# Which engine multiplies a head's gated outputs by their inverse root mean square: GpSimd before, VectorE after

### What is the reference?

```python
def hgrn2_branch(x, s0, w_in, lb, gnorm, w_out):
    proj = x @ w_in                                           # (B, L, 4*E_A)
    q, f_logit, i_in, gate = jnp.split(proj, 4, axis=-1)
    ...
    o, s_new = hgrn2_recurrence(q, log_f, v, s0)
    o = o * lax.rsqrt(jnp.mean(jnp.square(o), axis=-1, keepdims=True) + LN_EPS)
    o = o * gnorm.astype(jnp.float32).reshape(N_HEADS_A, HEAD_V)
    o = o.reshape(bsz, seq_len, E_A).astype(x.dtype) * jax.nn.silu(gate)
    return o @ w_out, s_new.astype(s0.dtype)
```

### What was edited?

`normed` moves from the GpSimd program to the VectorE program; the operation and its operands stay the same. The semaphore that counts it is renamed from gOT to vOT, and every wait on it keeps its value. On VectorE the pair of head k-2 stands in `step` behind the states and sample work of head k-1, ahead of `gated` of head k-1. In `step_last` the pair of head 14 stands behind the second mask, and the pair of head 15 at the end.

```diff
@@ program_pe, program_act, gated and program_dve's tail: every wait on gOT becomes vOT
-                pe.wait_ge(S["gOT"], U - 1)
+                pe.wait_ge(S["vOT"], U - 1)
                 out_item("a", p, 0, 0, 14, 15)
                 out_item("a", p, 0, 1, 14, 15)
...
-                pe.wait_ge(S["gOT"], U + 1)
+                pe.wait_ge(S["vOT"], U + 1)
                 out_item("a", p, 0, 0, 15, 16)
...
@@ program_dve
+            def normed(U):
+                gi, b = U // 2, U % 2
+                h = gi % H
+                v.wait_ge(S["vbg"], U + 1)
+                v.tensor_tensor(out=OT[:, h, b * 512:(b + 1) * 512], in0=BG[b], in1=RS[b], op=ALU.mult)._wait_ge(
+                    S["arex"], U + 1).then_inc(S["vOT"], 1)
@@ program_dve, step
                 if rec_s:
                     smask(si)
                     spread(si)
+                if k > 1:
+                    normed(U - 2)
+                    normed(U - 1)
@@ program_dve, step_last
                 mask(U + 1)
+                normed(U - 2)
+                normed(U - 1)
                 if old_s:
                     sstate(so, 2)
...
                 if rec_s:
                     sgated(p, H - 1)
                     sstate(si, 0)
+                normed(U)
+                normed(U + 1)
@@ program_pool, step
                 carried(gi)
-                if k > 1:
-                    normed(2 * gi - 2)
-                    normed(2 * gi - 1)
@@ program_pool, step_last
-                normed(2 * gi - 2)
-                normed(2 * gi - 1)
                 carried(gi)
...
-                normed(2 * gi)
-                normed(2 * gi + 1)
```

More of the change, by code:

```diff
@@ L132 @@
     "vres vstt vag vn1 vn2 vuz vot vnorm vmo vms "
-    "gc gms gTb gT0 gsout ggin gOT gsOT gS0B gXm guz gng gGF  gcv "
+    "gc gms gTb gT0 gsout ggin vOT gsOT gS0B gXm guz gng gGF  gcv "
     "d_par d_wst d_wsm d_gb d_ll d_rr d_lng d_lnb d_sp"
@@ L623, in step_last @@
                     if TILES[p][n] == 4:
-                        pe.wait_ge(S["gOT"], U + 2)
+                        pe.wait_ge(S["vOT"], U + 2)
                     if TILES[p][n] == 8:
@@ L762, in rln @@
                 if U > 1:
-                    a.wait_ge(S["gOT"], U - 1)
+                    a.wait_ge(S["vOT"], U - 1)
                 a.activation(out=RS[U % 2], in_=bank(6 if U % 2 else 7), func=AF.Ln, scale=1.0 / 128.0,
@@ L1089, in gated @@
                 if U > 1:
-                    v.wait_ge(S["gOT"], U - 1)
+                    v.wait_ge(S["vOT"], U - 1)
                 v.scalar_tensor_tensor(out=BG[b], in0=bank(5 if b else 7), scalar=gnc[:, h:h + 1], in1=TG[U % 4], op0=ALU.mult, op1=ALU.mult)._wait_ge(
                     S["asq"], U + 1).then_inc(S["vbg"], 1)
+            def normed(U):
[4 more added lines that the diff above has]
+                    S["arex"], U + 1).then_inc(S["vOT"], 1)
             def sgated(p, h):
@@ L1314, in program_dve @@
                     if n == 0:
-                        v.wait_ge(S["gOT"], 2 * R)
+                        v.wait_ge(S["vOT"], 2 * R)
                         v.wait_ge(S["d_lng"], 16 * (2 * p + 1))
@@ L1410, in decays @@
                                 op=ALU.subtract)._wait_ge(S["vscan"], U + 1).then_inc(S["ggin"], 1)
[L1412 to L1417, removed]
             def snormed(p, h):
```

### What does the profiler show before the change?

One profiled execution on the slowest core, in us unless ns is written; L12 is line 12 of the kernel. 1 busy time (PEld: TensorE's weight loads), 2 busy tenths in 40 slices (PEclk: granted clock), 3 DMA queues, 4 the chain that ended last, 5 costly groups with the idle time before them and its releaser, 6 DMA issues.

```text
span 1256.4 us, 25393 instructions; the slowest of 8 cores (1247.5 to 1256.4 us)
## 1 busy us (share of the span) xinstructions
PE 1200.2 (96%) x8992; PEld 666.7 (53%) x9136; DVE 832.3 (66%) x1468; ACT 734.2 (58%) x1404; POOL 630.2 (50%) x747
## 2 busy tenths in 40 slices
PE   4999999899999999999999999999999999999997
PEld 2655656566544445444465665666654444544443
DVE  3567767677687168636577778877769625883487
ACT  3678778688623357531368888988842435763300
POOL 4366755656621546662026676566660265566500
PEclk9999999999999999999999999999999999999999
DMA  9488887667666950399547988776567595008612
GB/s 206 69 137 167 164 158 139 121 129 165 149 158 143 143 92 2 48 143 157 155 110 140 161 146 156 165 165 152 118 144 177 117 143 92 2 1 121 116 67 76
DMA packets 103529, 157.41 MB, mean 125 GB/s; under 512 B 66288, under 2 KB 68336, under 8 KB 103408
## 3 DMA queue, kind: packets, MB, share of 16 engines
q0 software_dynamic: 22640, 78.80, 39.3%
q1 hardware_dynamic: 80768, 76.98, 24.5%
HBM read 192.73 MB, written 27.00 MB: 175 GB/s over the span
## 4 chain that ended last, share of the span: by engine, by line
PE 80%; DMA 6%; DVE 4%; ACT 3%; issue 3%; POOL 2%; SPq 0%; another core or an unknown queue 0%; DVEq 0%; ACTq 0%; POOLq 0%
PE PS L303 80%; DMA ARENA<-xp 2%; DMA XT<-ARENA 2%; POOL ARENA L1453 1%; DMA ARENA<-s 1%; ACT L683 1%; DMA WH<-wia 1%; DMA ARENA<-ARENA 1%; ACT ARENA L724 0%; ACT ARENA L759 0%; DVE ARENA L1028 0%; DVE ARENA L1091 0%; SPq L1734 0%; DVE ARENA L1130 0%; DVE ARENA L1133 0%
## 5 line engine op out<-in xcount | busy, mean ns | idle before, releaser
L303 PE MATMUL PS<-XT,WH 128*128 128x512 bf16 x2492 | 578.7, 381 | 10.5 <-issue 4.6
L303 PEld LDWEIGHTS PS<-XT,WH 128*128 128x128 bf16 x2560 | 241.7, 98 | 275.8 <-issue 10.8
L303 PE MATMUL PS<-WBIG,OT 128*128 128x512 bf16 x1000 | 224.2, 379 | 1.7 <-issue 0.3
L303 PEld LDWEIGHTS PS<-WBIG,OT 128*128 128x128 bf16 x1024 | 98.9, 98 | 118.1 <-issue 1.9
L683 ACT ACT_TABLE_LOAD x108 | 138.6, 1283 | 3.0 <-PEq L139 1.1
L1153 DVE SCALAR_TENSOR_TENSOR ARENA<-ARENA,PS 128x512 f32<-128x512 f32 (+1 forms) x80 | 46.6, 592 | 135.1 <-ACT ARENA L814 134.9
L303 PE MATMUL PS<-WH,XT 128*128 128x128 bf16 x2048 | 129.8, 219 | 3.2 <-issue 1.0
L303 PE MATMUL PS<-ARENA 128*128 128x128 bf16 (+4 forms) x1360 | 116.3, 208 | 11.7 <-DVE RR L1116 3.9
L303 PEld LDWEIGHTS PS<-WH,XT 128*128 128x128 bf16 x2048 | 119.6, 98 | 5.3 <-issue 1.1
L1453 POOL TENSOR_TENSOR ARENA<-ARENA,GB 128x512 bf16<-128x512 f32 (+1 forms) x68 | 86.7, 1304 | 66.0 <-DVE ARENA L1180 66.0
L1409 POOL TENSOR_TENSOR ARENA<-ARENA 128x4 f32<-128x4 f32 x64 | 43.6, 682 | 142.9 <-DVE ARENA L1028 142.7
(11 more groups left out here) (162 smaller groups left out, 1842.7 us busy)
## 6 DMA issues: line engine op xcount, KB each, us to landing
WH<-wia POOLq DMA_DIRECT2D x64, 512.0 KB, 10.1
ARENA<-s SPq DMA_DIRECT2D x32, 512.0 KB, 6.8
sso<-ARENA SPq DMA_DIRECT2D x32, 512.0 KB, 9.2
WH<-wuz POOLq DMA_DIRECT2D x32, 512.0 KB, 10.2
ARENA<-xp SPq DMA_DIRECT2D x24, 512.0 KB, 7.4
WBIG<-woa POOLq DMA_DIRECT2D x16, 512.0 KB, 8.5
WBIG<-wv POOLq DMA_DIRECT2D x16, 512.0 KB, 12.0
WBIG<-wob POOLq DMA_DIRECT2D x16, 512.0 KB, 9.2
```

The costliest lines, as they stand in the source:

```text
L303: return pe.matmul(out, lhsT=lhsT, rhs=rhs, start=start, stop=stop, skip_group_check=True)
```

### What were the times without the change?

| | before |
|---|---|
| median of 3 runs | 1257.02 us (1254.48 to 1257.07) |
| profiled execution, its own time | 1257.47 us |
| its span, slowest core | 1256.4 us |
| spans of the 8 cores | 1247.5 to 1256.4 us |
| TensorE (PE) busy | 1200.2 us, 96% |
| VectorE (DVE) busy | 832.3 us, 66% |
| ScalarE (ACT) busy | 734.2 us, 58% |
| GpSimd (POOL) busy | 630.2 us, 50% |
| `normed` on GpSimd (L1416) | 64 instructions, 79.9 us, 1268 ns each |
| `gated` on VectorE (L1091) | 64 instructions, 47.9 us, 750 ns each; idle ahead of them 95.6 us, all of it waiting for ScalarE L759 |
| TensorE's waits for GpSimd L1416 | none listed |
| TensorE's waits for VectorE's bias rows (L1116, L1120) | 3.9 us in 4 and 1.8 us in 2 |

### Faster or slower?

Change in run time: +0.74%.

| | before | after |
|---|---|---|
| median of 5 runs | 1256.8 us | 1265.2 us (1262.9 to 1268.5) |
| ratio after/before, 95% interval | | 1.0074 (1.0058 to 1.0091): slower |
| profiled execution, its own time | 1257.47 us | 1267.34 us |
| its span, slowest core | 1256.4 us | 1266.3 us |
| mean of all 8 cores, over all timed runs | 1251.1 us | 1259.2 us |

The last row takes away the luck of which core is the slowest: the cores became 8.1 us slower on average and also spread more, so the slowest of eight, which is the metric, moved by 8 to 10 us.

What follows compares the result with a forecast made beforehand. TensorE was taken to bound the kernel, busy 1200.2 of 1256.4 us. Last heads' 0.9 + 1.5 + 0.7 us less the bias rows' 1.2 us gave +1.9 us, so 1258.9 us, range 1256.4 to 1261.8.

Steps and rivals of the forecast that it cites:

- VectorE's pair costs 1.4 us: Ordinary and sample heads, ahead of the gating: at worst 0.1 us is pushed, the second gating idles 0.44 us anyway.
- The strongest rival: 15 sample heads: pair pushes gating and chain 0.2 us each, last heads' 3.1 us unrelieved, 1263 us; slower overall 0.38.
- Three bias-row waits: Sample heads: VectorE's small key operations shorten from 0.80 to 0.31 us; TensorE's three 0.6 us waits lose 0.4 each, -1.2 us.
- The last heads cost: Last head of each pass, where TensorE waits for the products: 0.9 and 1.5 us in pass 0, 0.7 in pass 1.
- The wait at the end of pass 0: First product stands behind a state addition needing TensorE's last matmul: 0.69 + 0.69 + 0.1, 1.5 us new idle time.
- The wait for head 14: Pass 0: pair starts behind a mask, ends near 337.6, TensorE went on at 336.68: 0.9 us lost; pass 1, 0.7 us.
- Taking the work off GpSimd: 64 multiplies of 1.27 us leave GpSimd; none of TensorE's listed waits is for them, so nothing shortens by itself.

### Why was the prediction wrong?

The forecast was 1258.9 us, within 0.2% of before; the kernel took 1265.2 us, 0.74% more (0.58 to 0.91).

**The main cause.** The multiply reads two tensors in SBUF. While such an operation and a GpSimd operation that reads SBUF were both due, one stood until the other was through: in a sample head GpSimd's first cast took 2.63 us instead of 1.03 because VectorE was ahead of it, and VectorE's second multiply 1.51 us instead of 0.67 because the cast was. In the new place GpSimd is just casting the sample state (sample heads) or multiplying it by its decays (ordinary heads). The multiply, 0.67 us alone, took 1.32 us on average and up to 3.1 us. With the same operations at the same place, but one input taken from PSUM instead of SBUF, each took 0.67 to 0.69 us and the kernel 1257.0 us. With the multiplies added to VectorE and none taken off GpSimd the kernel took 1263.3 us. With the change in the last head of each pass alone it took 1259.8 us.

Point by point:

- *VectorE's pair costs 1.4 us and fits the 1.31 us pause of a sample head; no cost in 30 of 32 heads.* This is the step that failed. The length was taken from an operation beside which GpSimd was idle. In a sample head the pair took 2.12 us, the gating came about 0.66 us late, and each sample head step of TensorE grew by 0.31 us in pass 0 and, from 19.51 to 19.76 us, by 0.25 us in pass 1: about 4 us over 14 such steps. Two ordinary steps of pass 0, in which GpSimd also masks the mixing weights, lost 0.9 us each, and nothing with the PSUM input. In the other ordinary steps the multiplies were stretched as well (3.24 us a pair), and it cost nothing, as forecast. The cores' irregular delays grew by 2.0 us on top, and the metric, the slowest of eight, takes more than the mean of these.
- *The strongest rival, that the pair does not fit the pause and pushes the gating by 0.2 us in each of 15 heads: 1263 us.* The place was right and the size near; the reason (a pause a little too short) was not. A pair of 1.27 us, with the PSUM input, left sample heads at 19.51 us.
- *Three bias-row waits shorten by 0.4 us each, because VectorE's small key operations no longer stand under GpSimd's multiply: -1.2 us.* Right in kind, and larger: TensorE's waits for bias rows fell by 2.0 us (5.7 to 3.7), and the three head steps that held them by 1.75 us. The small key operations went from medians of 0.89 and 0.76 us to 0.21 us each; the forecast had counted on 0.31.
- *The last heads cost 0.9 + 1.5 + 0.7 us.* Too much by about a third. The stretches from the last head on grew by 2.4 us, but 0.4 us of that in pass 1 is a sample head's again: it was there too when the last heads were left as before. With the moved pairs reading PSUM in all other heads they grew by 2.1 us. The wait at the end of pass 0, behind a state addition that itself needs TensorE, was 1.51 us as worked out. The wait for head 14 was 0.38 us, not 0.9, and in pass 1 none is listed: TensorE asks for the first product of the pair only, and the sum had counted to the end of the second.
- *Taking the work off GpSimd shortens nothing by itself.* TensorE never waited for it by name. The bias rows are the exception that the forecast itself had priced.

With the collisions taken away by the PSUM input, the kernel's 1257.0 us is what the rest of the sum describes: the last heads' cost and the bias rows' gain nearly cancel. The forecast had 1.9 us for them together, with a cost 1.0 us too high and a gain 0.6 us too low.

The evidence had been used in one direction only. The prediction itself noted that VectorE's small key operations last 0.80 us or more under GpSimd's multiply. They too read two tensors in SBUF, so the moved multiply, once on VectorE, could be expected to meet GpSimd's other work in the same way. The Trainium skill states it on the page "SBUF — State Buffer", section "Who interferes with whom": a VectorE instruction with two SBUF inputs contends with a GpSimd instruction that reads SBUF; one with at most one SBUF input, outside VectorE's 2-port modes, does not. The traces agree on both halves: 0.67 to 3.1 us with two SBUF inputs, 0.67 to 0.69 us with one, at the same place in the list.

Left open: what makes the transposes of some heads land late. They do so in the kernel before as well, and more in the changed one: from issue to landing a transpose took 2.9 us in the median on the slowest core before, 3.4 us after. It is not the small multiply held by the scans: with that multiply moved ahead of the casts its wait no longer reached the sample gating, and the irregular part (the mean slowdown of the cores less that of the quickest heads) was 3.2 us, against 2.0 us in the changed kernel. In that kernel the output-weight loads behind the casts were issued 2.3 us later than before in sample heads, in the changed one and in the one with the pair only added 1.1 us later. With the pair only added the irregular part was 0.9 us; with the PSUM input it was 0.7 us and with the last heads alone nothing, and in these two the loads were not late in sample heads. That fits loads and transposes crowding each other, but it was not tried. One thing speaks against collisions as its only source: in the trace with the PSUM input the 14 head steps of pass 1, in the mean of the cores, still took 258.7 us, against 256.2 before and 261.0 in the changed kernel.

### What carries over to other kernels?

Before moving an operation to another engine, look at what the neighbours do in the gap it is to fill, and not only at how long the gap is: in this kernel a VectorE operation with two SBUF inputs had no free gap while GpSimd read SBUF. The spread (shortest, median, longest) of one fixed shape can show such a collision, as 207/886/1014 ns of a small key operation did in the kernel before. A narrow spread proves nothing for another place: the like operation that gave the 0.69 us had 673/684/691 ns, because GpSimd was idle there or was the one that stood. And where a consumer waits for the first of a pair, cost the first, not the pair.

### What did the runs show of the hardware that was not expected?

- GpSimd comes off badly against a run of VectorE operations: its multiply of 64 columns, 0.31 us alone, stood 3.60 us, through four scans and two key operations issued back to back, and ended 0.2 us after the last of them. A one-for-one alternation would have let it in after 0.7 us. It is not always so: in the same head the waiting cast was let in between the two moved multiplies, and the second of them stood. What decides it was not tried.
- The same shut-out was in the kernel before, unseen: its two casts of one size took 3.02 us together where they meet VectorE's bf16 multiply, and 2.04 us together in the last head of pass 0, where they do not.
- Operations with one input in PSUM keep their length to within 3% beside all of this: the gating took 0.73 to 0.75 us in the kernels before and after, the PSUM-fed pair 669 to 685 ns.
